# Four of the eight page loads of a sequence begun by GpSimd's queue instead of SyncE's, in the sampling part of a sparse attention layer

## The chip, the cores and the metric

One core of a Trainium2 chip runs the whole program in one launch. The metric is the device time of that launch in microseconds, as the median of several runs. A core has TensorE for matrix products (PE in the profile, with its weight loads as PEld), VectorE (DVE), ScalarE (ACT) and GpSimd (POOL) for the rest, and SyncE (SP), which here does nothing but begin transfers from the chip's memory into the core's. Each of these engines runs its own list of instructions in order and waits on semaphores. A transfer is begun by an instruction of one of them and then carried by 16 DMA engines, which all the queues share. In the profile, SyncE's transfers are the queue called q1 hardware_dynamic and GpSimd's are q0 software_dynamic.

## What is computed

The reference is one inference step of a decoder with two layers, for a prompt of 256 tokens and for 8 sample sequences of 4 new tokens each. The change lies in the second layer, in the native sparse attention of the samples. Each sequence has 1024 past tokens, in 8 pages of 128 rows that lie anywhere in a pool; a page table says where. Cut to what matters:

```
def odd_mixer_sample(...):                      # 8 sequences, 4 new tokens each
    phys = page_table[n_idx, blocks // bpp] ... # pages of the "selected" branch, keys and values
    kw = jnp.concatenate([win_k, kwn], axis=1)  # window branch: the last 512 rows and the new ones
    ...
    o = nsa_attention(q, pos, kc, vc, fetch_sel, kw, vw, kwpos, gates)

# in nsa_attention, for each branch: scores, softmax, weighted sum of the values
    s_s = jnp.einsum('ntghd,ntgkd->ntghk', qg, ks)
    p_s = masked_softmax(s_s, smask)
    o_s = jnp.einsum('ntghk,ntgkd->ntghd', p_s, vs)
    o = g[..., 0:1] * o_c + g[..., 1:2] * o_s + g[..., 2:3] * o_w
```

All 16 past blocks are selected here, so every sequence reads all of its 8 pages, and the 512 rows of its window.

## The kernel before

The program is a chain of stages; between them lie large products of weights that stream through a ring of 4 slots, `RING`, of 1 MB each. The stage of the change handles the 8 sequences b = 0 to 7 one after the other. A sequence takes three loads of 1 MB, called units k = 0, 1, 2:

- k = 0 is the window's keys and values, one transfer (`in_win`, L1823 in the profile).
- k = 1 and k = 2 are four pages each, one transfer of 256 KB for each page (`in_slc`, L1827). Before each, the page number is read from the table into a register (`value_load`, L1826).

Units live in 8 buffers of 1 MB: the 4 ring slots and 4 spare ones (`SPARE`, the place of the split weights, which are not in use in this stage). Unit number 3b + k goes to buffer (3b + k) mod 8, by `place(b, k)`: 0 to 3 are ring slots, 4 to 7 spare. So a unit must wait until the one 8 places before it has been used: unit (b + 1, 2) until (b - 1, 0) is, unit (b + 2, 0) until (b - 1, 1), unit (b + 2, 1) until (b - 1, 2). TensorE signals that with `ring_used` and `spare_used`, in `outputs(b - 1)`; it tells of (b - 1, 0) and (b - 1, 1) with neighbouring instructions, after the first half of the products, and of (b - 1, 2) at the end.

All 24 units are begun by SyncE, in the order of b and k, each after a wait for its buffer (L1818 or L1820). After them SyncE goes on to the weights of the output projection (`w_out`, L1780).

TensorE does in turn: `scores(b + 1)`, `back(b - 1)`, `turned(b)`, `outputs(b)`. In `scores` the first four products of each half need units 0 and 1, and before the second half it waits for unit 2:

```
                for half in range(2):
                    if half:
                        pe.wait_ge(*cache_arrived(b, 2))
                    for g in range(G):
                        ...
                        mm = pe.matmul(PS[quad(g), 4 + half, 0:512]..., q[g], KS[half][:, g], ...)
```

These products are L1645, the products of `outputs` are L1676 (window) and L1679 (pages), the turning of the probabilities is L1657 and L1661. `cache_arrived(b, k)` says which semaphore, and at which value, tells that a unit has landed. GpSimd's list at this place has the writing out of new keys and values (`o["nsa_kv"]`, L1877) and next, after the whole stage, the load of `mem_x` (L1880).

Of the kernel before, what the change touches and what calls it, by code (L numbers as in the profile page):

```python
# [26 lines left out]
TP, NB, TS = 256, 8, 4  # L27
# [9 lines left out]
NPG = PAST // PAGE  # L37
# [8 lines left out]
SLOTS = 4  # L46
# [232 lines left out]
def build(nc, a, o, scratch):  # L279

    ring = Ring()
    Linear.chunks = Linear.tiles = Linear.halves = 0
    rounds = {}

    def stage(kind, n):
        st = Stage(kind, rounds.get(kind, 0), n)
        rounds[kind] = st.end
        return st
# [6 lines left out]
    for layer in range(2):  # L295
        s = L()
        s.n_mix = stage("norm", 1)
        if layer == 0:
            s.w_in = Linear(ring, EV_TILES)
            s.ret = stage("ret", H)  # L300
            s.prep = [(stage("prep", H), DQ, G_EV), (stage("prep", H), DK, G_EV + H)]
            s.att = stage("att", H)
            s.dil = stage("dil", NB)
            s.dil_first = ring.segment(4)
            s.dil_seg = ring.segment(8 * (NB - 1), (1,) * 8)
            s.dil_last = ring.segment(4)
        else:
            s.w_in = Linear(ring, OD_TILES)
            s.lru_seg = ring.segment(1)
            s.lru = stage("lru", H)  # L310
            s.prep = [(stage("prep", H), NQ, G_OD), (stage("prep", G), KCM, G_OD + H), (stage("prep", G), KSL, G_OD + 10),
                      (stage("prep", G), KWN, G_OD + 12)]
            s.att = stage("nsp", H)
            s.nsd = stage("nsd", NB)
            s.nsd_seg = ring.segment(3 * NB // 2, tuple(1 if (n // SLOTS * SLOTS + n) % 3 == 0 else 4 for n in range(3 * NB // 2)))
        s.w_out = Linear(ring, KT)
        s.n_kv = stage("norm", 1)
        s.w_kv = Linear(ring, 2 * HM)
        s.prep_k = (stage("prep", HM), MK, G_MK + HM * layer)
        s.n_mem = stage("norm", 1)  # L320
        s.w_q = Linear(ring, HM)
        s.prep_q = (stage("prep", HM), MQ, G_MQ + HM * layer)
        s.matt = stage("att", HM)
        s.mdec = stage("mdec", NB)
        s.mdec_seg = ring.segment(NB, (2,) * SLOTS)
        s.w_o = Linear(ring, KT, HM)
        s.n_mlp = stage("norm", 1)
        s.mlp = Linear(ring, 2 * FF // P)
        layers.append(s)
    ev, od = layers  # L330
# [9 lines left out]
    with ExitStack() as ctx:  # L340
        def sb(name, shape, dt=F32):
            return ctx.enter_context(nc.sbuf_tensor(name, shape, dt))
# [3 lines left out]
        def sem(name):  # L346
            if name not in sems:
                sems[name] = ctx.enter_context(nc.semaphore(name))
            return sems[name]
# [6 lines left out]
        PT = sb("pages", [1, NB * NPG], I32)  # L356
# [52 lines left out]
        ring_used = sem("ring_used")  # L409
# [11 lines left out]
        def slot(seg, j):  # L421
            return RING[:, seg.slot(j), :]
# [302 lines left out]
        def after_tiles(eng, w):  # L725

            eng.wait_ge(tile_free, w.end)
# [850 lines left out]
        spare_full, spare_used = [sem(f"spare_full{i}") for i in range(SLOTS)], sem("spare_used")  # L1578

        def place(b, k):  # L1580

            rounds, at = divmod(3 * b + k, 2 * SLOTS)
            return rounds, at % SLOTS, at >= SLOTS

        def cache_unit(b, k):
            rounds, i, spare = place(b, k)
            return SPARE[:, i, :] if spare else slot(od.nsd_seg, SLOTS * rounds + i)

        def cache_arrived(b, k):
            rounds, i, spare = place(b, k)  # L1590
            if not spare:
                j = SLOTS * rounds + i
                return ring_full[od.nsd_seg.slot(j)], od.nsd_seg.arrived(j)
            return spare_full[i], 16 * sum(1 if (2 * SLOTS * n + SLOTS + i) % 3 == 0 else 4 for n in range(rounds + 1))

        def cache_used(b, k):
            return spare_used if place(b, k)[2] else ring_used
# [170 lines left out]
        @block.sync  # L1768
        def _(sp):

            for dst, name in ((X[:, :, :], "x"), (CORE[:, :], "core"), (GAIN[:, :], "gain"), (SCL[:, :], "scl"), (PT[:, :], "pages")):
                sp.dma_start(dst, a[name]).then_inc(consts_in, 16)

            def fill(seg, loads):

                def unit(j, it):
                    copies = loads(j, it)
                    sp.wait_ge(ring_used, seg.may_fill(j, it))
                    for dst, src in copies:
                        sp.dma_start(dst, src).then_inc(ring_full[seg.slot(j)], 16)  # L1780
                whole = seg.units // seg.round
                if whole > 1:
                    with sp.Fori(0, whole) as it:
                        for j in range(seg.round):
                            unit(j, it)
                for j in range(seg.round * whole if whole > 1 else 0, seg.units):
                    unit(j, 0)

            def one(ap, i):
                return ap[bass.ds(i, 1)].rearrange("o p n -> (o p) n")  # L1790

            def weights(w, name):
                n = w.kt * P
                fill(w.seg, lambda j, it: [(slot(w.seg, j)[:, 0:n], a[name][j] if isinstance(it, int) else one(a[name], it * SLOTS + j))])

            for s in layers:
                layer = layers.index(s)
                if layer == 0:
                    weights(s.w_in, "ev_w_in")

                    def dil_loads(seg, j, k, b):

                        n, src, x = (2 * NKD, "dil_k", k) if b is None or (k is not None and j < 4) else (5 * 256, "dil_v", b)
                        return [(slot(seg, j)[:, 0:n], one(a[src], x * 4 + j % 4))]
                    fill(s.dil_first, lambda j, it: dil_loads(s.dil_first, j, 0, None))
                    fill(s.dil_seg, lambda j, b: dil_loads(s.dil_seg, j, b + 1, b))
                    fill(s.dil_last, lambda j, it: dil_loads(s.dil_last, j, None, NB - 1))
                else:
                    weights(s.w_in, "od_w_in")
                    fill(s.lru_seg, lambda j, it: [(slot(s.lru_seg, 0), a["lru_w"])])  # L1810
                    sp.wait_ge(consts_in, 80)
                    after_tiles(sp, s.w_in)
                    for b in range(NB):
                        for k in range(3):
                            rounds, i, spare = place(b, k)
                            j = SLOTS * rounds + i
                            if not spare:
                                sp.wait_ge(ring_used, s.nsd_seg.may_fill(j))  # L1818
                            elif rounds:
                                sp.wait_ge(spare_used, j - SLOTS + 1)  # L1820
                            unit, full = cache_unit(b, k), cache_arrived(b, k)[0]
                            if k == 0:
                                sp.dma_start(unit, a["win"][b]).then_inc(full, 16)  # L1823
                                continue
                            for n in range(4):
                                page = sp.value_load(PT[0:1, b * NPG + (k - 1) * 4 + n:b * NPG + (k - 1) * 4 + n + 1], min_val=0, max_val=a["slc"].shape[0] - 1)  # L1826
                                sp.dma_start(unit[:, n * 512:(n + 1) * 512], one(a["slc"], page)).then_inc(full, 16)  # L1827
                weights(s.w_out, f"w_out{layer}")
                weights(s.w_kv, f"mem_w_kv{layer}")
                weights(s.w_q, f"mem_w_q{layer}")  # L1830
                mseg = s.mdec_seg

                def mem_loads(j, it):
                    b = it * MSTEP + (layer * NB + j)
                    return [(slot(mseg, j)[:, 0:1024], one(a["mem_k"], b)), (slot(mseg, j)[:, 1024:2048], one(a["mem_v"], b))]
                fill(mseg, mem_loads)
                weights(s.w_o, f"mem_w_o{layer}")
                weights(s.mlp, f"mlp{layer}")

        @block.gpsimd  # L1840
        def _(pool):
# [12 lines left out]
            with pool.Fori(0, NB * NPG // SLOTS) as it:  # L1854
                for j in range(SLOTS):
                    page = pool.value_load(PT[0:1, bass.ds(it * SLOTS + j, 1)], min_val=0, max_val=a["cmp"].shape[0] - 1)
# [18 lines left out]
                                   gates_of[:, :, 3 * h:3 * h + 3]).then_inc(sem("gates_in"), 16)  # L1875
            after_prep(pool, od.prep[-1][0])
            pool.dma_start(o["nsa_kv"], BIG[:, KCM:KCM + 12, :]).then_inc(outs_out, 16)  # L1877
            pool.wait_ge(sem("nsd_done"), NB)
            pool.wait_ge(outs_out, out_value["nsa"])
            pool.dma_start(MX, a["mem_x"]).then_inc(mem_in, 16)  # L1880
# [290 lines left out]
```

## Time and profile before

| | |
|---|---|
| median of 3 runs | 3796.77 us (3787.79 to 3816.19) |
| the profiled execution | 3808.77 us, of which the span of the trace is 3807.2 us |
| PE busy | 3331.6 us (88% of the span) |
| DVE, ACT, POOL busy | 1842.6, 1293.6, 54.9 us |
| moved by the queue q1 (SyncE's) | 521.07 MB |
| moved by the queue q0 (GpSimd's) | 35.58 MB |

The stage of the eight sequences takes 124.3 us of the span, from 2491.7 to 2616.0 us. Times in the rows below are counted from the span's start.

### The profile page before, as it was taken

How to read it: one execution, taken by the hardware profiler on the slowest of the kernel's cores; microseconds unless marked ns; L12 is line 12 of the kernel's file. 1: busy time of each engine (PE TensorE's matmuls, PEld its weight loads, DVE VectorE, ACT ScalarE, POOL GpSimd, SP SyncE). 2: the span in 40 equal slices, each digit the busy share in tenths (PEclk: the TensorE clock that was granted, in tenths of full speed). 3: DMA queues.
4: the chain of work that ended last, by engine and by line, in shares of the span. 5: the costliest groups of instructions: out<-in, count | busy, mean ns of one | idle time of the engine just before them, and what ended most of it. 6: DMA issues, size and time to landing. Idle time of an engine off the chain costs nothing.

```text
span 3807.2 us, 63634 instructions
## 1 busy us (share of the span) xinstructions
PE 3331.6 (88%) x23462; PEld 3076.8 (81%) x23462; DVE 1842.6 (48%) x2953; ACT 1293.6 (34%) x1819; POOL 54.9 (1%) x101
## 2 busy tenths in 40 slices
PE   8999775789789999999999953667978999999998
PEld 7999453469669999999999951436966999999998
DVE  4444235345446555656564435534544645445453
ACT  4333004124434333333343324323443433333332
POOL 0000000000000000000000000100000000000000
PEclk9999558899879999999999976867987999999999
DMA  5444111774235555555455422035423444444443
GB/s 197 165 165 149 58 47 61 257 278 147 99 104 184 186 178 184 185 171 198 158 173 172 161 90 76 19 133 188 150 93 118 169 165 156 165 160 160 165 155 112
DMA packets 99939, 566.39 MB, mean 149 GB/s; under 512 B 12082, under 2 KB 13234, under 8 KB 45986
## 3 DMA queue, kind: packets, MB, share of 16 engines
q1 hardware_dynamic: 87842, 521.07, 39.9%
q0 software_dynamic: 8576, 35.58, 2.9%
q10 hardware_dynamic: 3456, 8.91, 0.7%
q8 instruction: 36, 0.59, 0.1%
q14 instruction: 29, 0.24, 0.0%
HBM read 549.75 MB, written 15.76 MB: 149 GB/s over the span
## 4 chain that ended last, share of the span: by engine, by line
PE 83%; DVE 6%; ACT 4%; DMA 3%; issue 2%; SPq 1%; DVEq 0%; ACTq 0%; POOL 0%; POOLq 0%
PE ps L567 23%; PE ps L574 23%; PE ps L568 23%; DMA ring<-in_dil_v 1%; PE ps L1257 1%; PE ps L1244 1%; PE ps L768 1%; DMA ring<-in_dil_k 1%; PE ps L869 1%; PE ps L863 1%; ACT arena L1479 1%; PE ps L1016 1%; PE ps L490 0%; PE ps L1132 0%; PE ps L1645 0%
## 5 line engine op out<-in xcount | busy, mean ns | idle before, releaser
L567 PE MATMUL ps<-x_hi,w_hi 128*128 128x288 f32 (+1 forms) x4560 | 1240.8, 298 | 33.1 <-DVE x_lo L529 20.3
L568 PE MATMUL ps<-x_lo,w_hi 128*128 128x288 f32 (+1 forms) x4560 | 1235.3, 297 | 0.0
L542 ACT ACTIVATE w_hi<-ring 128x1024 fp32r<-128x1024 f32 (+1 forms) x842 | 857.4, 1038 | 1013.6 <-PE ps L574 1007.3
L550 DVE TENSOR_TENSOR w_lo<-ring,w_hi 128x1024 fp32r<-128x1024 f32 (+1 forms) x842 | 974.9, 1198 | 50.8 <-ACT w_hi L542 50.8
L567 PEld LDWEIGHTS ps<-x_hi,w_hi 128*128 128x128 f32 x4560 | 866.6, 190 | 37.9 <-ACT w_hi L542 20.0
L568 PEld LDWEIGHTS ps<-x_lo,w_hi 128*128 128x128 f32 x4560 | 869.6, 191 | 0.1
L574 PE MATMUL ps<-x_hi,w_lo 128*128 128x288 f32 (+1 forms) x4560 | 708.9, 297 | 0.0
L574 PEld LDWEIGHTS ps<-x_hi,w_lo 128*128 128x128 f32 x4560 | 649.7, 190 | 0.0
L567 PE MATMUL ps<-hid_hi,w_hi 128*128 128x288 f32 x2048 | 558.5, 298 | 16.0 <-DVE hid_lo L703 16.0
L568 PE MATMUL ps<-hid_lo,w_hi 128*128 128x288 f32 x2048 | 556.2, 297 | 0.0
L567 PEld LDWEIGHTS ps<-hid_hi,w_hi 128*128 128x128 f32 x2048 | 387.6, 189 | 17.8 <-issue 17.8
L568 PEld LDWEIGHTS ps<-hid_lo,w_hi 128*128 128x128 f32 x2048 | 389.0, 190 | 0.0
L574 PE MATMUL ps<-hid_hi,w_lo 128*128 128x288 f32 x2048 | 317.4, 297 | 0.0
L574 PEld LDWEIGHTS ps<-hid_hi,w_lo 128*128 128x128 f32 x2048 | 291.4, 189 | 0.0
L643 DVE TENSOR_TENSOR big<-ps,rms 128x288 f32 (+2 forms) x117 | 53.0, 453 | 414.4 <-PE ps L574 407.5
L709 DVE TENSOR_TENSOR x<-x,ps 128x288 f32 (+1 forms) x128 | 58.1, 454 | 392.3 <-PE ps L574 392.3
L677 ACT ACTIVATE hid_hi<-relu 128x288 f32 x128 | 57.0, 445 | 527.9 <-DVE relu L697 527.9
L697 DVE SCALAR_TENSOR_TENSOR relu<-ps,rms 128x288 f32<-128x288 f32 x128 | 58.6, 458 | 262.7 <-PE ps L574 262.1
L646 DVE TENSOR_TENSOR x<-x,ps 128x288 f32 (+1 forms) x64 | 29.1, 454 | 121.6 <-PE ps L574 121.3
L703 DVE TENSOR_TENSOR hid_lo<-relu,hid_hi 128x288 f32 x128 | 58.7, 458 | 34.4 <-ACT hid_hi L677 34.4
L441 ACT ACTIVATE big<-x 128x288 f32 (+1 forms) x80 | 35.2, 440 | 96.2 <-DVE x L709 64.4
L766 PE MATMUL ps<-big,arena 128*128 x60 | 25.2, 505 | 47.4 <-DVE arena L784 46.2
(356 smaller groups left out, 2272.7 us busy)
## 6 DMA issues: line engine op xcount, KB each, us to landing
ring<-in_mlp SPq DMA_DIRECT2D x256, 1024.0 KB, 4.9
ring<-in_ev_w_in SPq DMA_DIRECT2D x56, 1024.0 KB, 4.9
ring<-in_od_w_in SPq DMA_DIRECT2D x37, 1024.0 KB, 4.8
ring<-in_w_out SPq DMA_DIRECT2D x32, 1024.0 KB, 4.9
ring<-in_dil_k SPq DMA_DIRECT2D x32, 640.0 KB, 6.0
ring<-in_dil_v SPq DMA_DIRECT2D x32, 640.0 KB, 5.7
ring<-in_mem_w_kv SPq DMA_DIRECT2D x16, 1024.0 KB, 4.8
cmp_pages<-in_cmp POOLq DMA_DIRECT2D x64, 256.0 KB, 2.9
```

Source lines behind the costliest of these rows:

```text
L542: act.activation(WH[:, (w.chunk + c) % CHUNKS, 0:cw], slot(w.seg, j)[:, half * CH:half * CH + cw], ACT.Copy).then_inc(w_hi, 1)
L550: dve.tensor_tensor(WL[:, (w.chunk + c) % CHUNKS, 0:cw], slot(w.seg, j)[:, half * CH:half * CH + cw], WH[:, (w.chunk + c) % CHUNKS, 0:cw]. ...
L567: pe.matmul(bank, h, hi[:, half * kc + k, 0:cols], start=(half == 0 and k == 0), stop=False)
L568: pe.matmul(bank, h, lo[:, half * kc + k, 0:cols], start=False, stop=False)
L574: mm = pe.matmul(bank, WL[:, buf, k * P:(k + 1) * P], hi[:, half * kc + k, 0:cols], start=False, stop=(half == w.per - 1 and k == kc - 1))
L643: dve.tensor_tensor(out, bank, RMS[:, 0:cols], ALU.mult).then_inc(tile_free, 1)
L677: act.activation(dyn(HH, it * 4 + j), RB[:, j % 2, :], ACT.Square).then_inc(hid_hi, 1)
L697: dve.scalar_tensor_tensor(out=RB[:, j % 2, :], in0=PS[:, (w.tile + j) % 4, 0:T], scalar=0.0, in1=RMS[:, 0:T], op0=ALU.max, op1=ALU.mult). ...
L703: dve.tensor_tensor(dyn(HL, it * 4 + j), QB[:, j % 2, :], dyn(HH, it * 4 + j).bitcast(F32), ALU.subtract).then_inc(hid_lo, 1)
L709: dve.tensor_tensor(x, x, PS[:, (w.tile + j) % 4, 0:T], ALU.add).then_inc(tile_free, 1)
L768: pe.matmul(PS[:, 4, 0:n], ONES, psq[:, 0:n], start=True, stop=True).then_inc(sem("prep_sum"), 1)
L863: mm = pe.matmul(PS[:, 7, b * TS:(b + 1) * TS], r_st[:, b * P:(b + 1) * P], r_qd[:, b * TS:(b + 1) * TS], start=False, stop=True, skip_gro ...
```

## The change

GpSimd's list gets, after the writing out of `nsa_kv`, the loads of unit k = 2 of all eight sequences: for each a wait for its buffer and four times a page number and a transfer. SyncE keeps k = 0 and k = 1. Buffers, sizes and the order of the products stay. Unit 2 gets semaphores of its own (`late_pages0` to `late_pages2`, by b mod 3), and the counts that the ring and the spare buffers expect are lowered by those of k = 2.

```
-            s.nsd_seg = ring.segment(3 * NB // 2, tuple(1 if (n // SLOTS * SLOTS + n) % 3 == 0 else 4 for n in range(3 * NB // 2)))
+            s.nsd_seg = ring.segment(3 * NB // 2, tuple((1, 4, 0)[(n // SLOTS * SLOTS + n) % 3] for n in range(3 * NB // 2)))
...
         def cache_arrived(b, k):
             rounds, i, spare = place(b, k)
+            if k == 2:
+                return sem(f"late_pages{b % 3}"), 64 * (b // 3 + 1)
...
+        def cache_load(eng, b, k):
+            rounds, i, spare = place(b, k)
+            j = SLOTS * rounds + i
+            if not spare:
+                eng.wait_ge(ring_used, od.nsd_seg.may_fill(j))
+            elif rounds:
+                eng.wait_ge(spare_used, j - SLOTS + 1)
+            unit, full = cache_unit(b, k), cache_arrived(b, k)[0]
+            if k == 0:
+                eng.dma_start(unit, a["win"][b]).then_inc(full, 16)
+                return
+            for n in range(4):
+                at_ = b * NPG + (k - 1) * 4 + n
+                page = eng.value_load(PT[0:1, at_:at_ + 1], min_val=0, max_val=a["slc"].shape[0] - 1)
+                eng.dma_start(unit[:, n * 512:(n + 1) * 512], a["slc"][bass.ds(page, 1)].rearrange("o p n -> (o p) n")).then_inc(full, 16)
...
                     for b in range(NB):
-                        for k in range(3):
...
+                        cache_load(sp, b, 0)
+                        cache_load(sp, b, 1)
...
             pool.dma_start(o["nsa_kv"], BIG[:, KCM:KCM + 12, :]).then_inc(outs_out, 16)
+            for b in range(NB):
+                cache_load(pool, b, 2)
             pool.wait_ge(sem("nsd_done"), NB)
```

SyncE's list before, where the first unit of the stage's steady turn is begun: the four pages of (2, 2) into a ring slot, behind a wait, then the window of (3, 0) and the first page of (3, 1). TENSOR_LOAD is the read of a page number, ISA are register instructions.

```order
L1826 TENSOR_LOAD pages [waits ring_used]
L1826 ISA x2
L1827 ISA
L1827 DMA ring<-in_slc 128x512
...
L1823 DMA ring<-in_win 128x2048 [waits ring_used]
L1826 TENSOR_LOAD pages [waits ring_used]
L1826 ISA x2
L1827 ISA
L1827 DMA ring<-in_slc 128x512
```

SyncE's list after, at the same place: the last page of (2, 1), then the window of (3, 0) and the first page of (3, 1).

```order
L1612 DMA spare<-in_slc 128x512
L1607 DMA ring<-in_win 128x2048 [waits ring_used]
L1611 TENSOR_LOAD pages [waits ring_used]
L1611 ISA x2
L1612 ISA
L1612 DMA ring<-in_slc 128x512
```

The window of (3, 0) now stands first behind its own wait, with nothing of (2, 2) before it.

GpSimd's list after, from the writing out of `nsa_kv` on, with the first page of (0, 2) and the end of the stage. Before, the row of `in_mem_x` followed that of `out_nsa_kv` at once.

```order
L1883 DMA out_nsa_kv<-big 128x3456 [waits prep_done]
L1611 TENSOR_LOAD pages [waits ring_used]
L1611 ISA x2
L1612 ISA
L1612 DMA ring<-in_slc 128x512
...
L1888 DMA big<-in_mem_x 128x16x256 [waits outs_out,nsd_done]
```

Between these two transfers GpSimd now has 32 page transfers, four for each sequence, and a wait at the first of each four.

## Rows read from the trace of the kernel before

**Rows 1.** Waits, 2485 to 2640: engine, line, awaited, total us, times, longest

```profile
PEld ps L1645 <- DMA spare<-in_slc: 13.3, 3, 5.4
PEld ps L1645 <- DMA ring<-in_slc: 11.4, 3, 4.4
PE ps L1645 <- DMA spare<-in_slc: 9.7, 3, 4.5
PE ps L1645 <- DMA ring<-in_slc: 7.5, 3, 3.2
```

**Rows 2.** Chain that ended last, 2533 to 2550: start us, us, what

```profile
2533.33 1.92 PE ps L1645 x4
...
2541.75 0.08 PE ps L1679
2541.83 0.25 SPq L1826
...
2542.53 0.34 SPq L1827
...
2545.82 3.46 DMA spare<-in_slc
...
2549.32 1.06 PE ps L1645
```

**Rows 3.** The same chain, 2480 to 2640: the last page of other turns

```profile
2514.01 3.64 DMA ring<-in_slc
...
2576.37 3.98 DMA spare<-in_slc
...
2591.77 2.84 DMA spare<-in_slc
```

**Rows 4.** Timeline of SyncE, 2540 to 2560: start, length, line, transfer, count

```profile
2542.53 3.63 SPq L1827 DMA_DIRECT2D spare<-in_slc  x4
2546.20 0.43 SPq L1823 DMA_DIRECT2D spare<-in_win  x1
```

**Rows 5.** Transfers begun in 2510.3 to 2511: count, size, us from issue to landing

```profile
ring<-in_slc SPq DMA_DIRECT2D x1, 256.0 KB, 2.8
```

**Rows 6.** Timeline of GpSimd, in brackets idle before it

```profile
1156.97 0.55 POOL L1858 DMA_DIRECT2D cmp_pages<-in_cmp  x1 [168.67 <-DVEq L716]
1158.28 0.54 POOL L1858 DMA_DIRECT2D cmp_pages<-in_cmp  x1 [0.76 <-issue]
1159.56 0.54 POOL L1858 DMA_DIRECT2D cmp_pages<-in_cmp  x1 [0.74 <-issue]
1160.84 0.54 POOL L1858 DMA_DIRECT2D cmp_pages<-in_cmp  x1 [0.74 <-issue]
...
2397.44 0.59 POOL L1877 DMA_DIRECT2D out_nsa_kv<-big  x1
2616.02 1.19 POOL L1880 DMA_DIRECT2D big<-in_mem_x  x1 [217.99 <-DVE ht L1740]
```

**Rows 7.** GpSimd's reads of page numbers, 1155 to 1163: first and last start

```profile
L1856 POOLq TENSOR_LOAD <-pages x4: 287/291/306, 1157.0 to 1161.2; - x4
```

**Rows 8.** Line 1858 in 1270 to 1970: count, ns, starts; us to landing

```profile
L1858 POOL DMA_DIRECT2D cmp_pages<-in_cmp x60: 537/539/542, 1270.2 to 1966.0; - x60
...
DMA to landing us min/median/max: 2.6/2.9/3.0
```

**Rows 9.** Transfers begun in 1161 to 1162: count, size, us to landing

```profile
cmp_pages<-in_cmp POOLq DMA_DIRECT2D x1, 256.0 KB, 6.6
```

**Rows 10.** Queues in 1159 to 1161.5: packets, MB, share; transfers begun there

```profile
DMA packets 146, 0.95 MB, mean 382 GB/s; under 512 B 16, under 2 KB 16, under 8 KB 43
...
q1 hardware_dynamic: 103, 0.84, 91.8%
q0 software_dynamic: 43, 0.11, 11.1%
...
cmp_pages<-in_cmp POOLq DMA_DIRECT2D x2, 256.0 KB, 5.6
```

More of the change, by code:

```diff
@@ L1593, in cache_arrived @@
                 return ring_full[od.nsd_seg.slot(j)], od.nsd_seg.arrived(j)
-            return spare_full[i], 16 * sum(1 if (2 * SLOTS * n + SLOTS + i) % 3 == 0 else 4 for n in range(rounds + 1))
+            return spare_full[i], 16 * sum((1, 4, 0)[(2 * SLOTS * n + SLOTS + i) % 3] for n in range(rounds + 1))
+        def cache_load(eng, b, k):
[13 more added lines that the diff above has]
+                eng.dma_start(unit[:, n * 512:(n + 1) * 512], a["slc"][bass.ds(page, 1)].rearrange("o p n -> (o p) n")).then_inc(full, 16)
         def cache_used(b, k):
@@ L1813, in _ @@
                     for b in range(NB):
-                        for k in range(3):
[L1815 to L1827, printed above, removed]
+                        cache_load(sp, b, 0)
+                        cache_load(sp, b, 1)
                 weights(s.w_out, f"w_out{layer}")
```

## The prediction

> **What bounds the kernel now.** The page's table of engines was read first: PE is busy for most of the span, and the products of weights make up nearly all of that. The change touches none of them. It touches one stage of 124.3 us, so the waits of that stage were read next [rows 1]. Two of the rows count idle TensorE before its products and two the idle of its weight loads, for the same waits; the products waited 9.7 + 7.5 = 17.2 us, six times, for pages at L1645. That is 0.45% of the time, and all that a perfect load could give back. Six is the number of sequences whose unit 2 must wait for a buffer: b = 2 to 7. For b = 0 and 1 it lands long before.
>
> Then the chain of waits shows how one turn closes [rows 2]. The second half of the scores starts at 2533.33; turning the probabilities and one copy by ScalarE follow; the last product that needs the old window unit lets the buffer go at 2541.8. SyncE's read of the first page number starts at 2541.83, its first transfer at 2542.53, its fourth at 2545.82, and that one lands 3.46 us later, at 2549.28. At 2549.32 the next second half starts. So a turn is a closed loop, and every microsecond between the release and the landing of the fourth page lies in it: 7.45 us here (2549.28 - 2541.83). In the six turns the last landing takes between 2.84 and 3.98 us [rows 3], which has the two ends and one of the four between, so this one stands near the middle.
>
> What SyncE begins after these pages isn't in the loop. The window of the sequence after next is begun at 2546.20, when the fourth late page is already under way [rows 4], and four pages of unit 1 follow; they are needed a whole turn later. So the late unit now goes first, by its place in SyncE's list, and has the DMA engines to itself.
>
> **What the change does to that loop.** All four late pages move together: the list of GpSimd has them one behind the other. The load of the late unit isn't split between two queues; it only changes its queue, and SyncE keeps the two units that are early anyway. Three things follow.
>
> *Issue.* SyncE begins a page every 1.10 us: (2545.82 - 2542.53) / 3 [rows 2], which is a read of the page number of about 0.7 us and the transfer's instruction. GpSimd did the same work in the previous layer's last product, where the first four pages needed no wait: they began 1.28 us apart, at 1156.97, 1158.28, 1159.56 and 1160.84 [rows 6]. Its next read of a page number starts as a transfer's instruction starts (1157.0 and 1156.97) [rows 6, 7], so from a read to its transfer it is 1.28 us, and from the release to the fourth transfer 4 x 1.28 = 5.12 us. SyncE took 2545.82 - 2541.83 = 3.99 us. That costs 1.13 us in each turn.
>
> *Landing alone.* A page of GpSimd's lands 2.9 us after it is begun, between 2.6 and 3.0 in 60 cases [rows 8]; these lie among the weights of a product. SyncE's first late page of a turn, with nothing else in flight, took 2.8 [rows 5], and its fourth 3.46, since it comes close behind three others. GpSimd's pages are a little further apart. If nothing disturbs them, the loop's part is 5.12 + 2.9 = 8.02 us instead of 7.45, or +0.57 us in each of six turns: +3.4 us. With 2.6 to land it would be 7.72, +0.27, +1.6 us: not below nothing, because the later issue alone outweighs the quickest landing seen. By "DMA: Bandwidth & Descriptors" of the Trainium skill, section "Specifications", a transfer begun by GpSimd has its first byte after about 1 us and one begun by SyncE after about 0.6; an estimate from that page would make the page land 0.4 us later than the 2.8 of SyncE's, at 3.2 instead of 2.9, and the sum +5.2 us in place of +3.4. The landings here are 2.9 and 2.8, so the trace shows only 0.1 of it.
>
> *Company.* This is the larger term. SyncE no longer has four pages to begin at the release: it stands waiting for the very next product's signal, and the window needs no page number. So a transfer of 1 MB starts about 0.1 us after the release, ahead of GpSimd's first page at 1.28, and four pages of unit 1 come behind it as fast as SyncE can begin them. In the last of the six turns two units of output weights, 1 MB each, stand in their place. The loop then has 2 MB beside its 1 MB, where it had none. The trace has one such stretch: the four unhindered pages of GpSimd met two loads of 1 MB that SyncE had begun. In 1159 to 1161.5 two of GpSimd's pages were already begun, and of the 0.95 MB that moved then only 0.11 were GpSimd's and 0.84 SyncE's [rows 10]. The fourth page took 6.6 us to land [rows 9], so that from the first issue to the last landing it took 1160.84 + 6.6 - 1156.97 = 10.47 us.
>
> How much of that comes back here? From both sides: the undisturbed sum of +0.57 a turn is the lower end. The upper end takes the disturbed stretch whole: 1.28 + 10.47 = 11.75 us instead of 7.45, +4.3 a turn, +26 us. Between them I take what the bytes allow at the rate of [rows 10], 382 GB/s, at which 1 MB takes 2.75 us and a page 0.69: if queues take turns, the fourth late page stands behind the window (2.75), three of unit 1's pages (2.06) and its own three fellows, and is itself the fourth (2.75), 7.56 us in all. The fixed part of a lone page is 2.8 - 0.69 = 2.1 us [rows 5]. From the window's start at 0.1: 0.1 + 7.56 + 2.1 = 9.8 us, against 7.45: +2.3 a turn, **+14 us** for six. I take this and not the upper end, because the stretch of [rows 9] had loads of weights only, and half of the company here is pages of the size of the late ones, begun no faster than 1.10 us apart.
>
> **What is hidden, and what has an answer.** The reads and transfers that SyncE loses were not late and free nothing: units 0 and 1 are needed a turn later. SyncE reaches the output weights some 4 us earlier (4 x 1.10), but at the stage's end the next thing late is not a weight: the last copy of VectorE is waited for, and GpSimd's `mem_x` starts with it at 2616.02 [rows 6]. GpSimd has been idle for 218 us at this place [rows 6], so that nothing of its own is delayed behind the new waits; it reaches them at 2398 (2397.44 + 0.59), so (0, 2) and (1, 2) have over 90 us until the stage begins at 2491.7. The last of its new waits ends before the stage does, so `mem_x` isn't delayed. The new semaphores and counts cost nothing: TensorE waits at the same place.
>
> **The rivals.** First, *undisturbed* (+3.4 us): the window's 2.75 us could be nearly over when GpSimd's pages come, and queues could share fairly. For it speaks that 60 pages of GpSimd's landed in 2.9 us beside SyncE's weights [rows 8]; against it, these were single pages, 60 in 696 us, and the four in a row fared otherwise [rows 9, 10]. It gives 3796.77 + 3.4 = 3800. "Trainium Kernel Development and Optimization" of the Trainium skill, section "Key Constraints", says that transfers begun from several engines run on the same 16 DMA engines, so that several issuers save issue time alone; the issue time saved is SyncE's, which nobody waits for, and by that rule too there is nothing to gain.
>
> Second, *starved* (+26 us): each late page waits for whole loads of SyncE's, as in [rows 9], and the last turn is worst. It gives 3823. From about +6.3 us a turn the kernel would be 1% slower; that would need more than the worst stretch seen.
>
> Third, on the other side, *faster*: the late unit lands sooner. That needs GpSimd's start to be as quick as SyncE's (0.7 us from the release instead of 1.28) and the landing at its least of 2.6 without company: 0.7 + 3 x 1.28 + 2.6 = 7.14 against 7.45, or -0.3 a turn, -2 us, 3795. It decides if the read of a page number is quicker outside of the loop in which the rows were taken, by over 0.57 us. Even all waits gone is -17 us, 3780. The list of GpSimd rules out that the four pages are divided between two queues, which would be the way to a real gain.
>
> **How the numbers follow.** The sum is made against the profiled execution, 3808.77 us, and gives 3808.77 + 14 = 3823; that execution is 0.3% above the median of the runs, and since the term is a handful of microseconds, the forecast is 3796.77 + 14 = 3811. Chances: the shared engines (+14) 0.5, undisturbed (+3) 0.23, starved (+26) 0.2, faster 0.07. The runs before lay 9 below to 19 above their median, so a median of a few runs may be some 8 off. The range goes from 3800 less 8, 3792, to 3823 and 8 more, 3831. A change of under 1% is about what a measurement of this kernel can't tell from none; 1% is 38 us, beyond every case worked out: same 0.93, slower 0.05, faster 0.02.
>
> **What the profile after would show.** Right: six waits of PE at L1645's successor for pages, 5 us each where the mean is now 17.2 / 6 = 2.9 us, in total some 31 us; a turn over 2 us longer than the 15.99 us (2549.32 - 2533.33) of [rows 2]; GpSimd's four transfers 1.28 us apart; SyncE's window begun ahead of GpSimd's first page; the fourth late page landing 4 to 5 us after its issue. Undisturbed would be landings of 2.9, starved of 6 and more. The forecast is wrong if GpSimd's transfers are less than 1.1 us apart, if the waits of PE shrink, or if PE waits for units 0 or 1 as well.

## The result: 0.4% slower, and the profile after

The changed kernel takes 3823.32 us (median of 20 runs, 3807.08 to 3833.61) against 3809.48 us of the kernel before in its 20 runs. The ratio is 1.0041, 95% interval 1.0028 to 1.0054; that is 15.6 us (0.0041 x 3809.48), between 10.7 and 20.6. The forecast was +14 us. A second series gave 1.0045 (1.0030 to 1.0060). The forecast time, 3811 us, is 12 us short of 3823.32 all the same: it was counted from the 3796.77 us of the first 3 runs, and the median of 20 runs lies 12.7 us above that. From the profiled execution (3808.77) the prediction had got 3823.

The waits of the stage in the profile after, 2485 to 2640 us (the columns are those of [rows 1]; L1663 is the line that was L1645):

```profile
POOL ring L1612 <- PE ps L1697: 101.3, 1, 101.3
...
PEld ps L1663 <- DMA spare<-in_slc: 22.8, 3, 8.6
PEld ps L1663 <- DMA ring<-in_slc: 22.3, 3, 7.9
...
PE ps L1663 <- DMA ring<-in_slc: 19.1, 3, 7.0
PE ps L1663 <- DMA spare<-in_slc: 18.4, 3, 7.7
```

TensorE's products still wait six times for late pages, but now 19.1 + 18.4 = 37.5 us in all where it was 17.2 [rows 1]: 20.3 us more. No wait for the window or for unit 1 has come up, and GpSimd's own wait for TensorE (the first row) costs nobody anything.

How long the stage is can be read at two marks: the first window product of `scores(0)`, and ScalarE's first splitting of the stage's result (L523). The views of the two lines, of the kernel before:

```profile
L1644 PE MATMUL ps<-ring,arena x16: 589/990/1061, 2491.9 to 2575.3; 128*32 128x512 f32 x16
...
2615.58 4.32 ACT L523 ACTIVATE x_hi<-ht 128x1152 fp32r<-128x1152 f32 x4 [6.51 <-DVE ht L1740]
```

and of the one after:

```profile
L1662 PE MATMUL ps<-ring,arena x16: 697/1041/1061, 2475.6 to 2572.0; 128*32 128x512 f32 x16
...
2619.65 4.33 ACT L523 ACTIVATE x_hi<-ht 128x1152 fp32r<-128x1152 f32 x4 [6.51 <-DVE ht L1758]
```

From 2491.9 to 2615.58 it took 123.7 us, from 2475.6 to 2619.65 it takes 144.1: 20.4 us more, the same as the added wait. Between the marks the products themselves take as long as before: TensorE is busy for 77.5 us where it was 78.0, at the same mean granted clock of 0.67 (a mean over the stretch, between its two levels of 1.2 and 2.4 GHz, 0.5 and 1). The rows by stretch, before and after (stretch, its length, busy us of PE, PEld, DVE, ACT and POOL, granted clock, share of the DMA engines, GB/s):

```profile
2491.90:2615.60 123.70, 77.98 (x784) 45.53 (x776) 42.90 (x143) 34.15 (x88) 0.00 (x0) 0.67 0.49 171
```

```profile
2475.60:2619.70 144.10, 77.50 (x784) 45.70 (x778) 42.93 (x143) 34.31 (x88) 12.91 (x24) 0.67 0.40 146
```

(The stage begins 16 us earlier here, and 15 of these were there ahead of everything that was changed: GpSimd's load of `lru_par` was begun at 2221.31 against 2236.44. The granted clock of the whole execution was 0.914 against 0.908.)

One turn of the chain in the profile after, 2541 to 2562 (start, us, what), beside [rows 2]:

```profile
2541.13 1.92 PE ps L1663 x4
...
2549.56 0.08 PE ps L1697
2549.63 0.28 POOLq L1611
...
2550.76 0.29 POOLq L1611
...
2554.20 5.92 DMA ring<-in_slc
...
2560.17 1.92 PE ps L1663 x3
```

And the two queues in the same turn, in the timelines of SyncE and GpSimd:

```profile
2549.65 0.34 SPq L1607 DMA_DIRECT2D ring<-in_win  x1
2551.85 3.63 SPq L1612 DMA_DIRECT2D ring<-in_slc  x4
```

```profile
2550.78 0.54 POOL L1612 DMA_DIRECT2D ring<-in_slc  x1 [15.20 <-issue]
...
2554.20 0.54 POOL L1612 DMA_DIRECT2D ring<-in_slc  x1 [0.60 <-issue]
```

The buffer goes free at 2549.6. GpSimd reads its first page number at 2549.63 and begins its transfers at 2550.78 to 2554.20; SyncE has begun the window at 2549.65. The fourth late page lands at 2554.20 + 5.92 = 2560.12. From release to landing that is 10.49 us, where it was 7.45 [rows 2]. In the six turns the last landing takes 5.39 to 6.62 us, where it was 2.84 to 3.98 [rows 3].

What moved meanwhile, in 2552 to 2554 and then in 2554 to 2560 (packets, MB, share of the engines):

```profile
DMA packets 105, 0.79 MB, mean 397 GB/s; under 512 B 6, under 2 KB 6, under 8 KB 10
...
q1 hardware_dynamic: 101, 0.78, 92.4%
q0 software_dynamic: 4, 0.02, 2.3%
```

```profile
DMA packets 895, 2.10 MB, mean 350 GB/s; under 512 B 134, under 2 KB 134, under 8 KB 891
...
q1 hardware_dynamic: 578, 1.06, 46.5%
q0 software_dynamic: 316, 1.03, 43.5%
```

In the first two microseconds GpSimd's first two pages were begun, and the third on its way, but nearly all that moved was SyncE's window. After that the queues shared by halves until both were done. So the late unit landed together with all of SyncE's 2 MB and not ahead of them: SyncE's last page, begun at 2555.1, took 5.1 us, to 2560.2.

### The profile page after: what moved, and what is told of

Same layout as the page of the kernel before. It is cut to its first block, busy times and chain, and to the rows that moved or that the text cites. A ratio compares the mean times of both kernels' runs of the same rounds, so it can differ in the third digit from the quotient of the medians.

```text
span 3805.5 us, 63634 instructions
## 1 busy us (share of the span) xinstructions
PE 3305.2 (87%) x23462; PEld 3059.6 (80%) x23462; DVE 1843.1 (48%) x2953; ACT 1295.3 (34%) x1819; POOL 72.3 (2%) x133
## 4 chain that ended last, share of the span: by engine, by line
PE 82%; DVE 6%; ACT 4%; DMA 4%; issue 3%; DVEq 0%; ACTq 0%; POOLq 0%; SPq 0%; POOL 0%
PE ps L567 23%; PE ps L574 23%; PE ps L568 23%; DMA ring<-in_dil_v 1%; PE ps L1257 1%; PE ps L1244 1%; DMA ring<-in_dil_k 1%; PE ps L768 1%; PE ps L869 1%; PE ps L863 1%; ACT arena L1479 1%; PE ps L1016 1%; DMA ring<-in_slc 0%; DMA spare<-in_slc 0%; PE ps L1132 0%
```

## The experiments

Where a run is told with a wait, that is TensorE's wait for late pages by the view of waits, as above (17.2 us before). The stage is measured between the two marks above. Ratios are to the kernel before, with 95% intervals, from 6 to 20 timed runs of each version; waits and stage are those of one profile each.

| run | TensorE's wait for late pages, us | stage, us | ratio |
|---|---|---|---|
| before | 17.2 | 123.7 | 1 |
| the change | 37.5 | 144.1 | 1.0041 (1.0028 to 1.0054) |
| the change again | 37.8 | 142.7 | 1.0045 (1.0030 to 1.0060) |
| all of SyncE's company held | 21.7 | 124.9 | 0.9983 (0.9969 to 0.9997) |
| the same again | 20.9 | 127.0 | 1.0004 (0.9987 to 1.0020) |
| only unit 1 held (window goes first) | 26.2 | 132.3 | 1.0018 (1.0004 to 1.0032) |
| only the window held | 29.3 | 136.1 | 1.0038 (1.0023 to 1.0054) |
| queues exchanged | 34.3 | 139.4 | 1.0042 (1.0023 to 1.0061) |
| late unit divided | 26.2 | 132.2 | 1.0023 (1.0008 to 1.0037) |
| late unit divided, company held | 8.3 | 113.2 | 0.9966 (0.9952 to 0.9979) |
| before, page numbers read ahead | 10.2 | 114.3 | 0.9969 (0.9958 to 0.9980) |
| divided, held, and read ahead | 3.3 | 107.0 | 0.9956 (0.9941 to 0.9972) |

**The change again.**

> The changed kernel once more, for a second profile beside new timed runs. In the first profile the stage took 20 us longer than before (from its first scores to the splitting of its result), while the medians of 20 runs each differ by 13.8 us. If the stage's loss is stable, the stage is again 20 us longer (six turns with 10 to 11.5 us from release to landing); then either the ratio is nearer to 1.005 with more runs, or some 6 us are given back outside of the stage. If the stage's length varies from run to run, it is 14 us longer here.

The stage is 142.7 us, 19.0 longer than before: its loss is stable. Both timed intervals reach past 20 us (10.7 to 20.6 and, at 0.0030 to 0.0060 of 3805.71, 11.4 to 22.8), so that stage and time agree within them; the middle of the timed ones is 2 to 5 us lower (17.1 against 19.0, 15.6 against 20.4), which stays open. Between single executions the rest of the program differs by more than that: the start of the stage alone moved by 16 us, as above.

**All of the company held.** SyncE keeps its two units, but begins them only when the late unit of the turn has landed:

```
 for b in range(NB):
+    if b >= 3:
+        sp.wait_ge(*cache_arrived(b - 1, 2))
     cache_load(sp, b, 0)
     cache_load(sp, b, 1)
+sp.wait_ge(*cache_arrived(NB - 1, 2))       # ahead of the output weights
```

> SyncE's loads of the same turn (the window and unit 1 of the sequence after next, and at the end the output weights) wait until GpSimd's late unit has landed, so that GpSimd's pages have the DMA engines to themselves. Company theory: the fourth late page lands 2.9 to 3.5 us after its issue, as SyncE's did before, the part from release to landing is 1.15 + 3.39 + 3.2 = 7.7 us, the six turns lose 1 to 2 us in all and the ratio to the kernel before is 1.000 (0.999 to 1.001). Slow-queue theory (GpSimd's own transfers take long to land): still 5.4 to 6.6 us to land and a ratio of 1.004 to 1.005. A third outcome: the early units come too late for the next turn, and TensorE waits at the first half of the scores instead; then the ratio is over 1.002 with short landings.

Two turns of its chain:

```profile
2525.48 0.29 POOLq L1611
...
2530.05 2.89 DMA ring<-in_slc
...
2532.98 1.92 PE ps L1663 x4
...
2541.47 0.27 POOLq L1611
...
2546.21 3.86 DMA spare<-in_slc
...
2550.11 1.92 PE ps L1663 x3
```

The same pages, begun by the same queue of GpSimd, now land 2.89 and 3.86 us after their issue, as SyncE's did. From release to landing it is 7.46 and 8.60 us. In all six turns the landings are 2.65 to 3.86 us, where the change had 5.39 to 6.62. So GpSimd's queue isn't slow; its company makes it so. The first bytes of the first of these turns move in 2526.65 to 2528, after the issue at 2526.65:

```profile
q0 software_dynamic: 8, 0.03, 21.9%
...
ring<-in_slc POOLq DMA_DIRECT2D x2, 256.0 KB, 3.1
```

With the company there, nothing to speak of had moved by 2554, 3.2 us after the issue at 2550.78. TensorE doesn't wait for units 0 and 1, which now come later.

> The fully held version once more. Its stage took 124.9 us in the profile against 123.7 before, but its timed runs were 0.17% faster than the kernel before (6.5 us). If the timed gain is real, the ratio is again 0.998 and something outside of the stage is quicker; if it was scatter, the ratio is 1.000 (0.999 to 1.001), as its stage says.

The gain of the first series did not come back: 1.0004. In neither profile is the stage shorter than before (124.9 and 127.0 us against 123.7), so that scatter is the likely reason.

**Which company.** Of SyncE's two loads at the release one at a time is held:

```
 cache_load(sp, b, 0)                        # the window, at the release
+if b >= 3:
+    sp.wait_ge(*cache_arrived(b - 1, 2))
 cache_load(sp, b, 1)
```

> As the changed kernel, but of SyncE's loads only the window starts at the release; the four pages of unit 1 wait until GpSimd's late unit has landed (the output weights at the end are not held). It tells which part of the company costs the 3.4 us a turn. If the window in front does it (1 MB ahead of the first page, 2.75 us): the turns stay 2 to 3 us longer than before, ratio 1.003 to 1.004. If it is the pages that alternate with the late ones: nearly all is won back but for the last turn, ratio 1.000 to 1.001. If both share it in proportion to bytes: 1.002.

and, in the other run, with the two loads exchanged, so that the window is held. In both the output weights of the last turn are not.

> As the changed kernel, but SyncE begins the four pages of unit 1 at the release and holds the window until GpSimd's late unit has landed (the order of the two units is exchanged for that; the output weights at the end are not held). From the runs so far a turn (last product that needs the old buffer, to the second half of the scores) is 7.96 us before, 11.35 with the change, 8.49 with all held, 9.24 with the window alone as company. If the parts add up, pages alone make it 8.49 + 11.35 - 9.24 = 10.6 us, the stage is 13 to 16 us longer than before, ratio 1.003 to 1.0035. If the window in front is what makes the pages costly (they stand behind it in one queue and meet the late pages as a burst), pages alone cost little: turns of 8.6 to 9.3, ratio 1.000 to 1.002.

The last page of a turn landed 3.71 and 3.98 us after its issue with the window alone as company, and 4.89 and 5.49 with unit 1's pages alone; the rows of the second:

```profile
2532.17 4.89 DMA ring<-in_slc
...
2550.33 5.49 DMA spare<-in_slc
```

Against the held version's 21.3 us (mean of two), the window adds 4.9 us of waits (26.2 - 21.3), the pages 8.0 (29.3 - 21.3); together that is 12.9 of the 16.2 of the change (37.5 - 21.3). So of the two guesses the parts nearly add up, and the pages, which run beside the late ones to the end, cost more than a window that is ahead and mostly over. In the last turn of both, the weights were there too. Without that turn the difference is plainer: from release to landing the five others take 40.7 us together with all held (the first series), 43.8 with the window alone, 49.7 with the pages alone and 54.2 with the change, so that the window adds 3.1 us and the pages 9.0 of 13.5.

**Queues exchanged.** SyncE begins the late unit and nothing else, GpSimd the window and unit 1.

```
-cache_load(sp, b, 0); cache_load(sp, b, 1)          # SyncE
+cache_load(sp, b, 2)
-cache_load(pool, b, 2)                              # GpSimd
+cache_load(pool, b, 0); cache_load(pool, b, 1)
```

> The queues are exchanged: SyncE begins the late unit alone, GpSimd the window and unit 1. Slow-queue theory: SyncE's late pages are as quick as before (7.5 us from release to landing), the ratio is 1.000. Company theory: the same 2 MB now start from GpSimd's queue beside SyncE's late pages, these land later than the 2.8 to 4.0 us of before, about 5, and the turns lose 1 to 3 us each: a ratio of 1.002 to 1.005. If only transfers that were begun first delay others, the loss is smaller, since SyncE's first page starts 0.7 us after the release and GpSimd's window at about the same time.

SyncE's fourth page in one turn of that chain and, in the last row, in the last turn; and the window that GpSimd begins in the first of these turns:

```profile
2528.03 0.34 SPq L1607
...
2531.32 6.92 DMA ring<-in_slc
...
2606.46 3.17 DMA spare<-in_slc
```

```profile
2527.62 0.53 POOL L1602 DMA_DIRECT2D spare<-in_win  x1 [13.64 <-PE ps L1692]
```

SyncE's pages, begun 1.10 us apart as ever, now take 6.92 us to land; in the five turns with company it is 4.99 to 7.91, more than the 5 that were expected. In the last turn GpSimd has no sequence left to load for, the late unit is without company, and its fourth page takes 3.17. The loss is nearly that of the change (34.3 us of waits). Which queue is which matters little; that the late unit has company does.

**The late unit divided.** SyncE begins its pages 0 and 1, in the order of the kernel before, GpSimd its pages 2 and 3.

```
 cache_load(sp, b, 0)
 cache_load(sp, b, 1)
+cache_load(sp, b, 2, (0, 1))
-cache_load(pool, b, 2)
+cache_load(pool, b, 2, (2, 3))
```

> The late unit itself is divided: SyncE begins its pages 0 and 1 and then the window and unit 1 as before, GpSimd pages 2 and 3. By both theories the issue is shorter: SyncE's second page is begun 0.7 + 1.1 = 1.8 us after the release, GpSimd's second 1.15 + 1.13 = 2.3 us. Company theory: two pages of each queue and the beginning of a window share the engines, landing 3 to 4.5 us after issue, 5.5 to 6.8 us from release to landing instead of 7.5: 4 to 12 us won, ratio 0.997 to 0.999. Slow-queue theory (5.4 to 6.6 us to land whatever the company): 7.7 to 8.9, ratio 1.000 to 1.002.

A miss by the ranges given: 1.0023, where company theory said a gain. GpSimd's second page and SyncE's next window in one turn:

```profile
2524.11 6.51 DMA ring<-in_slc
```

```profile
2522.55 1.44 SPq L1612 DMA_DIRECT2D ring<-in_slc  x2
2524.03 0.43 SPq L1605 DMA_DIRECT2D spare<-in_win  x1
```

SyncE, done with two pages instead of four, begins the window about 2.2 us after the release (2521.8), where it was 4.37 (2546.20 - 2541.83) [rows 2, 4], and so at the moment at which GpSimd begins its last page; that page takes 6.51 us. In the six turns it is 6.5 to 7.8, and 8.8 to 10.0 from release to landing. By itself this run is nearer to what slow-queue theory had said. I had counted the beginning of a window only. So the hold was put on this version too:

> The late unit divided between the queues (two pages each) as in the run before, and SyncE's window and unit 1 (and the output weights) held until both halves have landed. Company theory: SyncE's second page is begun 1.8 us after the release, GpSimd's second 2.3, each lands 2.9 to 3.5 us later, 5.2 to 5.8 us from release to landing instead of 7.5: 10 to 14 us won against the kernel before, ratio 0.9965 (0.995 to 0.998). If dividing itself is the cost (two queues on the same engines, whatever else runs): no better than the divided version without the hold, 1.002.

It came out as company theory said, 0.9966, with 6.0 to 6.1 us from release to landing in five turns, a little over the 5.2 to 5.8 expected. In these the two halves have the engines nearly to themselves, and the shorter issue is worth its 9 us of waits. In the third turn SyncE came to its two late pages only behind the window and the unit that had been held (the window begun at 2513.94, the second late page at 2521.51).

**The kernel before, with the page numbers read ahead of the wait.** SyncE alone, as before:

```
+pages = [sp.value_load(...) for n in range(4 if k else 0)]
 sp.wait_ge(...)                               # the buffer
-    page = sp.value_load(...)                 # one ahead of each transfer
 sp.dma_start(unit[:, n * 512:(n + 1) * 512], one(a["slc"], page))
```

> The kernel before, with SyncE alone, but a unit's four page numbers are read ahead of the wait for its buffer, so that the transfers follow one another at about 0.45 us instead of 1.10. It asks whether the issue, which the change meant to share, is worth anything. Issue theory: the fourth page is begun 1.5 us after the release instead of 4.0; then 1 MB at 382 GB/s bounds the landing, some 5.0 us from release to landing instead of 7.5, 15 us won, ratio 0.996 (0.995 to 0.998). If the DMA engines were the limit already: no change, 1.000.

In a turn of its chain the transfers follow at 0.52 us:

```profile
2547.13 0.34 SPq L1828
...
2548.68 4.30 DMA ring<-in_slc
...
2553.03 1.05 PE ps L1645 x4
```

0.9969: the issue is worth as much without a second queue. From the first issue to the landing it is 2548.68 + 4.30 - 2547.13 = 5.85 us for 1 MB, less than the 6.75 of [rows 2]. In the six turns it is 5.8 to 7.8, not the 5.0 that were expected, and the waits fell by 7.0 us and not by 15.

**Divided, held and read ahead.**

> Divided late unit, held company, and page numbers read ahead of the waits, on both queues. If issue is what remains after the hold: SyncE's pages begin 0.1 and 0.5 us after the release, GpSimd's 0.6 and 1.2, and the bytes bound the landing at about 5 us, the same as for SyncE alone with the reads ahead: ratio 0.996. If two queues bring bytes faster than one: 0.994 or less.

3784.73 us, 0.9956 of the kernel before and the shortest of all; 3.3 us of waits are left. It beats both kernels. By its interval it is not told apart from the two versions above it in the table, but its stage is 6 to 7 us shorter than theirs. Not all that the stage gives back is waiting: it is 16.7 us shorter than before and the waits 13.9, and TensorE is busy in it for 67.5 us at a mean granted clock of 0.77, where it was 78.0 at 0.67 (with the reads ahead alone 72.5 at 0.72). How much of the rest that makes is not shown. SyncE alone with the reads ahead and the company held was not run, so that what dividing adds to holding is open.

## Why the prediction came out right, and which of its terms were off

The sign and the mechanism were right, and the timed size nearly: +14 us forecast, +15.6 us timed. The stage and its waits lost 19 to 20 us, so that the sum was too small by some 6 us, and that the timed difference comes nearer to it is luck as far as the runs show. Step by step:

- *The loop.* That all of the time between a release and the last landing lies on the path: the added waits (20.3 us) and the added length of the stage (20.4 us) are the same, and in the table every version that lost or gained waits against the kernel before lost or gained length of the stage.
- *All four late pages move together.* Right: GpSimd's four transfers stand alone in its timeline, and dividing them takes a version of its own.
- *Issue.* Forecast 5.12 us from release to the fourth transfer, measured 4.57 in the turn above (2554.20 - 2549.63). GpSimd begins a page every 1.14 us ((2554.20 - 2550.78) / 3), not 1.28. The row taken was from a loop with a register for its count [rows 6], while the new list is written out; that this is the reason is likely, but no run shows it. In five of the six turns it is 4.55 to 4.74, and in the fifth 6.08, as the fourth transfer begins 2.67 us after the third there, in the second profile of the change as well (2.66); the cause is open:

```profile
2570.88 0.54 POOL L1612 DMA_DIRECT2D spare<-in_slc  x1 [0.60 <-issue]
2573.55 0.54 POOL L1612 DMA_DIRECT2D spare<-in_slc  x1 [2.12 <-issue]
```

The mean of the six is 4.85, and SyncE's was 4.11, so that the queue's own issue costs 0.74 us a turn, where 1.13 was forecast.
- *Landing alone.* Forecast 2.9; with all company held 2.65 to 3.86, on average 3.18, like SyncE's 2.84 to 3.98. The sum of both is met exactly, 8.02 us from release to landing on average in the held version: the issue was too dear there by 0.27 and the landing too cheap by 0.28, which is luck. The "undisturbed" +3.4 us shows as 21.3 - 17.2 = +4.1 us of waits. SyncE's late unit did not quite have the engines to itself before: the window was begun 0.38 us behind the fourth page (2546.20 - 2545.82) [rows 2, 4], which took 3.46 us to land. The 0.4 us by which GpSimd's first byte is later in "DMA: Bandwidth & Descriptors" of the Trainium skill, section "Specifications", can't be seen in these landings. In the packets of the traces it is 0.27: the first one of a lone page starts 1.24 us after GpSimd's instruction (2526.65, held version) and 0.97 us after SyncE's (2510.35, kernel before).
- *Company.* Named as the larger term, rightly, and mis-sized: from 8.02 us undisturbed to 9.8, 1.8 a turn, was forecast; measured is 37.5 - 21.3 = 16.2 us of waits in six turns, 2.7 each. Two parts of that step fell short. It let the fourth late page stand behind three of unit 1's pages, and it stood beside all four, to the end; and it took 382 GB/s throughout, where 2554 to 2560 had 350. With the fourth page counted in (0.69), the prediction's own sum is 10.45 us from release to landing, where the six turns have 10.3 to 11.5, on average 10.9. "DMA: Bandwidth & Descriptors" of the Trainium skill, section "Queues, rings and completion order", says that each DMA engine takes turns between its queues and drains a whole packet of descriptors, some 9 to 17, from one before it goes to the next. The trace agrees in both stretches as far as its sums go: nearly the whole window went first (64 KB for each engine, 1 MB / 16), with 0.02 MB of GpSimd's beside it, and pages, 16 KB for each engine from either queue, then shared evenly, 1.06 against 1.03 MB. The profile does not say which engine moved a packet, so that an engine's part goes as a whole is inferred. Packet by packet, as the profile counts them, they did not alternate (578 against 316).
- So of the two terms the undisturbed one was nearly met, and the company was too cheap by 0.9 us a turn; that is what the 14 us lack of the 19 to 20 us that the stage lost.
- *The rivals.* Undisturbed fell by the landings of 5.4 to 6.6 us, and it is what the held version does. Starved asked for 11.75 us from release to landing; in the six turns, read like the one above, it was 10.3 to 11.5, on average 10.9, about half way between the forecast's 9.8 and that rival. Faster was excluded by the issue: 1.15 us from the read to the first transfer, not the 0.7 that it needed.
- *The signs named ahead.* The turn above is 3.05 us longer than that of [rows 2] (2560.17 - 2541.13 = 19.04), and SyncE's window is begun ahead of GpSimd's first page, as forecast. The landings were to be 4 to 5 us and are 5.39 to 6.62, the waits some 31 us and are 37.5; both are the company's missing part. At 1.14 us the transfers are only just not "less than 1.1 us apart".
- *What was hidden* stayed hidden: no wait for units 0 and 1, and `mem_x` still starts on VectorE's last copy.

That company and not the queue is the cause is shown three ways: taken away, the loss goes (held); put beside SyncE's pages instead, it comes back (exchanged); and of its two parts each brings back a share.

## What to carry to other kernels

A second queue does not add a second path to memory: here SyncE's queue alone moved 397 GB/s, and both together 350. Ask which transfer of a loop is the late one, and what stands behind it in its queue now: that order lets the late one go first, and moving it to another queue gives this away. To make a late load quicker, shorten its own issue (read its addresses ahead of the wait) or divide it between queues, and hold back what isn't urgent until it has landed.

## What the runs showed of the hardware that I had not expected

- What was begun first went first, in large pieces: beside a 1 MB load of SyncE's that was begun 1.1 us earlier, GpSimd's pages moved 0.02 of 0.79 MB in 2 us, and half of everything afterwards.
- It works both ways: SyncE's fourth pages beside loads of GpSimd's took 4.99 to 7.91 us to land, against 2.84 to 3.98 in the kernel before. In the turn shown, SyncE's first page was begun 0.41 us after GpSimd's window (2528.03 - 2527.62), and its first packet started 2.70 us after its instruction, where a lone one had needed 0.97.
- GpSimd begins page transfers with a page number read for each nearly as fast as SyncE, 1.14 us apart against 1.10; from the first read to the first transfer it takes 1.15 us against 0.70.
